# First stage of an adaLN trunk: the conditioning columns loaded in four wide groups and summed by rows on VectorE

## The chip, the cores and the metric

The kernel runs on one core of a Trainium2 chip. The metric is the time of one execution on the device in microseconds (us). Each version is judged by the median of several executions; one further execution is profiled.

## The reference, cut to what matters

One decoder layer over 256 tokens of width 2048, in float32. The change touches only how the first modulation and the first projections are computed:

```python
cond = jax.nn.silu(c)                                   # (1, 2048)
mod = (cond @ w_mod[l] + b_mod[l]).reshape(b, 6, 1, 2048)
h = rmsnorm(x, norm1_g[l]) * (1 + mod[:, 1]) + mod[:, 0]   # shift1 = mod 0, scale1 = mod 1
proj = h @ w_in[l]                                      # head groups A, B, C, D
...                                                     # mixers, w_out, gate1
h = rmsnorm(x, norm2_g[l]) * (1 + mod[:, 4]) + mod[:, 3]
x = x + mod[:, 5] * moe(h)                              # 16 experts, 2 chosen per token
return rmsnorm(x, final_g)
```

`w_mod` is 2048 x 12288. The first stage needs its columns 0 to 4095 only (shift1 and scale1), 33.6 MB, and the rows of `w_in` for the three column groups of head group D and the key/value columns of head group B, 14.7 MB.

## The kernel before

Everything that SyncE loads in the first two parts of the kernel is one list of items, `ITEMS`, made by `stream()` (L68). Items go through slots of 2 MB in SBUF: the first `NFIRST` = 24 items through six slots in turn, the later ones through four. SyncE (block from L293) goes through the list in order. Ahead of each item it waits until the last item in that slot is used (`used`, L250); the wait also holds up every item behind it. There are four kinds of items that matter here: `("cols", k)` is a column block of `w_mod` (128 columns of shift and the 128 of scale for the same channels, over all 2048 rows, in two transfers of 1 MB); `("first", j)` is 256 rows of `w_in` in the 1792 columns named above (two transfers, 1.5 MB and 256 KB); `("mod", r, k)` is 128 rows of 4096 later columns of `w_mod`; `("g", g, half)` is half a column group of `w_in`. The order at first is two column blocks, one `first`, eight times.

In the first stage there are 16 blocks of 128 channels. For each block k:

- ScalarE multiplies the first seven row tiles by `cond` (`multiply_cols`, L456), and VectorE the other nine (L1172, recorded under the helper's line L1126). Both write one buffer, `prod`. VectorE then sums the 16 row tiles with a strided reduction (L1177) into `red`.
- TensorE sums over partitions with two one-column matmuls against ones (`sum_cols`, L668).
- VectorE adds the bias, forms the factor and modulates block k of the transposed, normalised input (`finish_h1`, L1158 to L1164).
- TensorE runs the first projections of block k (`first_groups`, L678 to L687): eight products of 256 columns, two of 512, one of 256 and two of 128. Every float32 product shows as two matmul records.

`prod` is a single buffer, so block k + 1 is multiplied only once block k is reduced. TensorE's order is `sum_cols(k)`, `first_groups(k - 1)`. Ahead of this, ScalarE forms the sums of squares of x (L462), VectorE the diagonal of the reciprocal norms (L1153), and TensorE transposes x with it (L700) in four batches; the fourth goes into the banks of the first and waits for ScalarE's copy of it (L480). In ScalarE's program these copies stand behind nine small transfers that ScalarE issues (L466 to L476).

After the first stage (from L493, at 207.8 us) come the rest of the projections in the order of `STEPS` with the mixers between them, where VectorE also accumulates the 32 `mod` items (L1144), then the output projection, and from about 600 us the mixture of experts, 12 weight chunks of 2 MB for each of 16 experts.

Of the kernel before, what the change touches and what calls it, by code (L numbers as in the profile page):

```python
# [67 lines left out]
def stream():  # L68
# [5 lines left out]
    for j in range(KT // 2):  # L74
        items += [("cols", 2 * j), ("cols", 2 * j + 1), ("first", j)]
# [13 lines left out]
def trunk(nc, x, c, w_mod, b_mod, norm1_g, norm2_g, w_in, w_out, conv_a_w, gn_a, attn_sinks, gn_b,  # L89
# [3 lines left out]
    with ctx:  # L93
# [38 lines left out]
        ACT_TILES = 7  # L132
        prod = at(YT, KT, 2 * P)
        red = at(XG + 2072, NT, 2 * P)
# [115 lines left out]
        def used(it):  # L250

            if it[0] == "cols":
                return ev("cols_summed"), it[1] + 1
            return (mod_used, mod_no[it] + 1) if it[0] == "mod" else (proj_used, pe_no[it] + 1)
# [39 lines left out]
        def _(sp):  # L294
# [9 lines left out]
            for n, it in enumerate(ITEMS):  # L304
# [8 lines left out]
                elif it[0] == "cols":  # L313

                    dst = dst.rearrange("p (r m n) -> p r m n", m=2, n=P)
                    for m in range(2):
                        src = w_mod[0, :, m * D + it[1] * P:m * D + (it[1] + 1) * P]
# [114 lines left out]
        def _(act):  # L432
# [17 lines left out]
            def multiply_cols(k):  # L450

                w = arrived(act, ("cols", k)).rearrange("p (r n) -> p r n", n=2 * P)
                if k > 0:
                    act.wait_ge(ev("red_ready"), k)
                for r in range(ACT_TILES):
                    ins = nc.scalar.activation(prod[:, r, :], w[:, r, :], ACT.Copy, scale=cond[:, r:r + 1])  # L456
                ins.then_inc(ev("cols_multiplied"), 1)


# [5 lines left out]
            multiply_cols(0)  # L465
# [12 lines left out]
            for b in range(4):  # L478
                act.wait_ge(ev("xT"), b + 1)
                nc.scalar.activation(h1T[:, 4 * b:4 * b + 4, :], bank(2 * (b % 3), 2).rearrange("p (k n) -> p k n", n=SEQ),  # L480
                                     ACT.Copy).then_inc(ev("h1_raw"), 1)

# [3 lines left out]
            for k in range(1, KT):  # L486
                multiply_cols(k)
# [167 lines left out]
        def _(pe):  # L655
# [6 lines left out]
            def sum_cols(k):  # L662

                pe.wait_ge(ev("red_ready"), k + 1)
                if k > 0:
                    pe.wait_ge(ev("h1_ready"), k)
                for m in range(2):
                    ins = mm(bank(6)[:, m:m + 1], red[:, k % 2, m * P:(m + 1) * P], ones[:, 0:1],  # L668
                             start=True, stop=True)
                ins.then_inc(ev("cols_summed"), 1)  # L670
# [32 lines left out]
            pe.wait_ge(ev("cond_ready"), 1)  # L703
            sum_cols(0)
# [895 lines left out]
```

## Time and profile before

| | us |
|---|---|
| median of 3 executions (lowest, highest) | 1665.43 (1664.67, 1665.95) |
| profiled execution, its time | 1669.2 |
| profiled execution, span from first to last instruction | 1667.5 |
| TensorE busy in the span | 1513.2 (91%) |
| VectorE busy | 652.4 (39%) |
| ScalarE busy | 233.7 (14%) |

A busy time is a sum over instructions and says little about a stage. DMA share is the mean busy share of 16 DMA engines; it can pass 1 when packets overlap. The granted clock is a share of TensorE's full 2.4 GHz.

### The profile page before, as it was taken

Reading aid. Unit: us, or ns where it says so; the run is one execution under the profiler, and the core shown is the slowest. Engines: PE = TensorE matmul, PEld = TensorE weight load, DVE = VectorE, ACT = ScalarE, POOL = GpSimd, SP = SyncE. Lnnn points to the kernel's source line nnn. Section 1 sums busy time; section 2 is a strip of 40 time slices with the busy share of each in tenths; the row PEclk is TensorE's granted clock in tenths of the full one; section 3 lists DMA queues with packets and bytes.
Section 4 is the critical chain, followed back from the end, with each engine's and each line's share of the span. In section 5 each row is a group of like instructions: output and inputs, shape, how many; then the busy total and the mean of one; then the engine's idle time right before and its main releaser. Section 6 shows DMA issues by size and latency. Waiting matters only on the chain.

```text
span 1667.5 us, 18174 instructions
## 1 busy us (share of the span) xinstructions
PE 1513.2 (91%) x8030; PEld 936.8 (56%) x8030; DVE 652.4 (39%) x698; ACT 233.7 (14%) x444; POOL 13.9 (1%) x21
## 2 busy tenths in 40 slices
PE   2688899999999989999899898899999998999995
PEld 2566688788844555455355355355465553648543
DVE  3999836788676033221221221221112212202213
ACT  4222132211110112011011011011010110101102
POOL 2000000000000000000000000000000000000000
PEclk8788899999999989999999999999999999999998
DMA  9999767689888379999999999999969999986993
GB/s 285 290 280 291 273 249 306 245 339 353 315 335 329 110 299 375 410 412 414 412 411 414 413 410 405 413 408 405 372 243 360 391 414 412 411 343 247 408 397 162
DMA packets 189377, 573.63 MB, mean 344 GB/s; under 512 B 9782, under 2 KB 77514, under 8 KB 168138
## 3 DMA queue, kind: packets, MB, share of 16 engines
q1 hardware_dynamic: 183720, 566.33, 88.9%
q10 hardware_dynamic: 5540, 5.50, 1.0%
q8 instruction: 103, 1.69, 0.4%
q14 instruction: 14, 0.11, 0.0%
HBM read 569.71 MB, written 2.10 MB: 343 GB/s over the span
## 4 chain that ended last, share of the span: by engine, by line
PE 55%; DMA 25%; DVE 13%; ACT 5%; issue 1%; ACTq 1%; SPq 0%; DVEq 0%
PE ps L1005 23%; DMA mem<-in_moe_w_up 22%; PE ps L723 7%; DVE mem L1177 6%; PE ps L1029 6%; PE ps L931 5%; PE ps L954 4%; PE ps L1025 3%; DVE mem L1144 3%; ACT mem L456 3%; PE ps L976 2%; DVE mem L1126 2%; DMA mem<-in_w_out 1%; DMA mem<-in_w_in 1%; DVE mem L1255 1%
## 5 line engine op out<-in xcount | busy, mean ns | idle before, releaser
L1005 PE MATMUL ps<-mem 128*64 128x512 f32 (+1 forms) x2048 | 518.9, 606 | 50.9 <-DMA mem<-in_moe_w_up 50.8
L1005 PEld LDWEIGHTS ps<-mem 128*64 128x64 f32 (+1 forms) x2048 | 177.1, 146 | 359.3 <-issue 356.9
L1126 DVE TENSOR_TENSOR mem<-mem,ps 128x1024 f32<-128x1024 f32 x84 | 98.8, 1206 | 391.7 <-PE ps L976 216.6
L1126 DVE TENSOR_TENSOR mem<-ps,mem 128x512 f32<-128x512 f32 (+6 forms) x113 | 72.2, 676 | 351.3 <-PE ps L1029 205.2
L723 PE MATMUL ps<-mem 128*128 128x256 f32 x896 | 196.5, 380 | 3.3 <-DMA mem<-in_w_in 2.1
L1029 PE MATMUL ps<-mem 128*64 128x256 f32 x1792 | 198.0, 382 | 1.6 <-issue 1.6
L723 PEld LDWEIGHTS ps<-mem 128*128 128x128 f32 x896 | 169.5, 190 | 27.5 <-DMA mem<-in_w_in 2.3
L1029 PEld LDWEIGHTS ps<-mem 128*64 128x64 f32 x1792 | 130.6, 138 | 64.5 <-issue 3.1
L1144 DVE SCALAR_TENSOR_TENSOR mem<-mem 128x4096 f32<-128x4096 f32 x32 | 143.4, 4483 | 18.1 <-DMA mem<-in_w_mod 17.2
L630 ACT ACTIVATE mem<-ps 128x1024 f32<-128x1024 f32 x16 | 16.4, 1023 | 819.6 <-PE ps L1005 819.6
L954 PEld LDWEIGHTS ps<-mem 128*128 128x128 f32 x1024 | 118.5, 194 | 14.5 <-issue 14.5
L954 PE MATMUL ps<-mem 128*128 128x128 f32 x1024 | 122.4, 279 | 2.9 <-DVE mem L1457 2.9
L931 PE MATMUL ps<-mem 128*128 128x512 f32 x256 | 116.0, 613 | 2.7 <-DMA mem<-in_w_out 2.7
L1177 DVE TENSOR_REDUCE mem<-mem 128x256 f32<-128x4096 f32 x16 | 114.0, 7126 | 9.8 <-ACT mem L456 9.3
L1126 DVE TENSOR_TENSOR mem<-mem 128x512 f32<-128x512 f32 (+7 forms) x120 | 100.8, 858 | 6.9 <-ACT mem L531 3.1
L931 PEld LDWEIGHTS ps<-mem 128*128 128x128 f32 x256 | 50.0, 198 | 64.6 <-issue 63.6
L678 PE MATMUL ps<-mem 128*128 128x256 f32 x256 | 82.6, 494 | 0.0
L976 PE MATMUL ps<-mem 64*128 64x256 f32 (+1 forms) x512 | 71.2, 389 | 1.9 <-issue 1.1
L678 PEld LDWEIGHTS ps<-mem 128*128 128x128 f32 x256 | 64.1, 256 | 12.8
L976 PEld LDWEIGHTS ps<-mem 64*128 64x128 f32 (+1 forms) x512 | 53.0, 187 | 32.3 <-issue 27.3
L456 ACT ACTIVATE mem<-mem 128x256 f32<-128x256 f32 x112 | 46.4, 495 | 104.1 <-DVE mem L1177 104.1
L1462 DVE COPY mem<-ps 128x512 f32<-128x512 f32 x16 | 11.1, 692 | 125.4 <-PE ps L964 125.4
(240 smaller groups left out, 746.4 us busy)
## 6 DMA issues: line engine op xcount, KB each, us to landing
mem<-in_moe_w_gate SPq DMA_DIRECT2D x64, 2048.0 KB, 17.2
mem<-in_moe_w_up SPq DMA_DIRECT2D x64, 2048.0 KB, 18.3
mem<-in_moe_w_down SPq DMA_DIRECT2D x64, 2048.0 KB, 21.0
mem<-in_w_mod SPq DMA_DIRECT2D x32, 2048.0 KB, 8.6
mem<-in_w_mod SPq DMA_DIRECT2D x32, 1024.0 KB, 11.1
mem<-in_w_in SPq DMA_DIRECT2D x14, 2048.0 KB, 13.4
mem<-in_w_out SPq DMA_DIRECT2D x8, 2048.0 KB, 12.8
mem<-in_w_in SPq DMA_DIRECT2D x8, 1536.0 KB, 6.4
```

The source lines that it names most:

```text
L456: ins = nc.scalar.activation(prod[:, r, :], w[:, r, :], ACT.Copy, scale=cond[:, r:r + 1])
L678: mm(ps[:, m * SEQ:(m + 1) * SEQ], w[:, m * P:(m + 1) * P], h1T[:, k, :], start=(k == 0 and m % 2 == 0), stop=(k == KT - 1 and m % 2 == 1) ...
L723: ins = mm(two[:, m * SEQ:(m + 1) * SEQ], w[:, kk, m * P:(m + 1) * P], h1T[:, k, :], start=(k == 0 and m % 2 == 0), stop=(k == KT - 1 and ...
L931: ins = mm(bank(2 * (n % 2) + t), yT[:, kt, t * P:(t + 1) * P], w[:, kk, :], start=(half == 0 and kk == 0), stop=(half == 1 and kk == 7))
L954: ins = mm(o, x1[:, t, kt * P:(kt + 1) * P], pos1h[:, t, :], start=(t == 0), stop=(t == NT - 1))
L976: ins = mm(bank(b + h)[:, t * 256:(t + 1) * 256], pgT[e % 2][rows, 2 * h + t, :], y_sb[rows, c0:c0 + 256], start=True, stop=True)
L1005: ins = mm(o, x0, ws[m][:, kk, hf * 512:(hf + 1) * 512], start=(kt == 0), stop=(kt == KT - 1))
L1025: ins = mm(bank(own(e) + n4)[:, cs], hidT[:, f, XH * h:XH * h + P], wc, start=(f == 0 and h == 0), stop=(f == 7 and h == 1), skip_group_ch ...
L1029: ins = mm(bank(own(e) + n4)[XH * h:XH * h + XH, cs], hidT[:, f, 0:XH], wc, start=(f == 0), stop=(f == 7))
L1126: return V.tensor_tensor(o, a, b, op)
L1144: V.scalar_tensor_tensor(acc[r], w, cond[:, k:k + 1], acc[r], ALU.mult, ALU.add).then_inc(mod_used, 1)
L1177: V.reduce_sum(red[:, k % 2, :], prod.rearrange("p r n -> p n r"), AX).then_inc(ev("red_ready"), 1)
```

## The change

`stream()` now lists four groups: four `("cols", g, i)` items, then two `first` items. An item of group g holds 512 + 512 columns and 512 rows (i selects the rows), so a row of a transfer is 512 floats where it was 128; the bytes are the same and there are still two transfers of 1 MB per item. A slot of columns is free once VectorE has read it (`cols_used`), not once TensorE has summed. VectorE does the whole accumulation: for each 128-row tile one instruction over 1024 columns, the first of a group a multiplication, the other 15 a multiply-add into `accg`, which has two halves used in turn. TensorE sums a group over partitions with eight one-column matmuls in the order sum, then four `first_groups`. VectorE finishes four blocks at once. ScalarE's `multiply_cols` is gone, and its four copies of the transposed x now stand ahead of its nine small transfers.

```diff
-    for j in range(KT // 2):
-        items += [("cols", 2 * j), ("cols", 2 * j + 1), ("first", j)]
+    for g in range(KT // 4):
+        items += [("cols", g, i) for i in range(4)] + [("first", 2 * g), ("first", 2 * g + 1)]
...
-        ACT_TILES = 7
-        prod = at(YT, KT, 2 * P)
-        red = at(XG + 2072, NT, 2 * P)
+        accg = at(YT, 2, 1024)
...
             if it[0] == "cols":
-                return ev("cols_summed"), it[1] + 1
+                return ev("cols_used"), 4 * it[1] + it[2] + 1
...
-                    dst = dst.rearrange("p (r m n) -> p r m n", m=2, n=P)
+                    dst = dst.rearrange("p (r m n) -> p r m n", m=2, n=4 * P)
                     for m in range(2):
-                        src = w_mod[0, :, m * D + it[1] * P:m * D + (it[1] + 1) * P]
+                        src = w_mod[0, it[2] * 4 * P:(it[2] + 1) * 4 * P, m * D + it[1] * 4 * P:m * D + (it[1] + 1) * 4 * P]
...
-            multiply_cols(0)
+            for b in range(4):
+                act.wait_ge(ev("xT"), b + 1)
+                nc.scalar.activation(h1T[:, 4 * b:4 * b + 4, :], bank(2 * (b % 3), 2).rearrange("p (k n) -> p k n", n=SEQ),
+                                     ACT.Copy).then_inc(ev("h1_raw"), 1)
...
-            for k in range(1, KT):
-                multiply_cols(k)
...
+            def sum_cols(g):
+
+                pe.wait_ge(ev("cols_used"), 4 * g + 4)
+                for kk in range(4):
+                    for m in range(2):
+                        c0 = m * 4 * P + kk * P
+                        ins = mm(bank(6)[:, 2 * kk + m:2 * kk + m + 1], accg[:, g % 2, c0:c0 + P], ones[:, 0:1],
+                                 start=True, stop=True)
...
-            pe.wait_ge(ev("cond_ready"), 1)
-            sum_cols(0)
             pe.wait_ge(ev("h1_raw"), 4)
-            for k in range(1, KT):
-                sum_cols(k)
-                first_groups(k - 1)
-            first_groups(KT - 1)
+            for g in range(KT // 4):
+                sum_cols(g)
+                for k in range(4 * g, 4 * g + 4):
+                    first_groups(k)
...
+            def finish_h1(g):
+
+                dve.wait_ge(ev("cols_summed"), g + 1)
+                four = mod1[:, 8 * g:8 * g + 8].rearrange("p (k m) -> p k m", m=2)
+                link(tt(four, bank(6)[:, 0:8].rearrange("p (k m) -> p k m", m=2),
+                        b1.rearrange("p (m k) -> p k m", m=2)[:, 4 * g:4 * g + 4, :], ALU.add))
+                link(V.scalar_tensor_tensor(a1[:, 4 * g:4 * g + 4], four[:, :, 1], 1.0,
+                                            cols[:, c_n1 + 4 * g:c_n1 + 4 * g + 4], ALU.add, ALU.mult))
+                dve.wait_ge(ev("h1_raw"), g + 1)
+                for k in range(4 * g, 4 * g + 4):
+                    V.tensor_scalar(h1T[:, k, :], h1T[:, k, :], a1[:, k:k + 1], mod1[:, 2 * k:2 * k + 1],
+                                    ALU.mult, ALU.add).then_inc(ev("h1_ready"), 1)
+
+            for g in range(KT // 4):
+
+                a = accg[:, g % 2, :]
+                for i in range(4):
+                    w = arrived(dve, ("cols", g, i)).rearrange("p (r n) -> p r n", n=1024)
+                    for r in range(4):
+                        k = 4 * i + r
+                        if k == 0:
+                            ins = V.tensor_scalar(a, w[:, r, :], cond[:, k:k + 1], None, ALU.mult)
+                        else:
+                            ins = V.scalar_tensor_tensor(a, w[:, r, :], cond[:, k:k + 1], a, ALU.mult, ALU.add)
+                        if r < 3:
+                            link(ins)
+                    ins.then_inc(ev("cols_used"), 1)
+                    dve.wait_ge(ev("cols_used"), 4 * g + i + 1)
+                finish_h1(g)
```

## Rows read from the trace of the kernel before

**Rows 1.** The page, span in 40 slices of 41.7 us: TensorE, its clock, DMA rate

```profile
PE   2688899999999989999899898899999998999995
PEclk8788899999999989999999999999999999999998
GB/s 285 290 280 291 273 249 306 245 339 353 315 335 329 110 299 375 410 412 414 412 411 414 413 410 405 413 408 405 372 243 360 391 414 412 411 343 247 408 397 162
```

**Rows 2.** Chain that ended last, 161 to 223 us: start us, us, what

```profile
161.52 2.91 ACT mem L456 x7
...
164.64 7.14 DVE mem L1177
...
171.86 2.91 ACT mem L456 x7
...
207.83 1.03 ACT mem L493
208.90 14.08 PE ps L723 x64
```

**Rows 3.** TensorE in order of time: start, us, instructions [idle before <-releaser]

```profile
18.94 7.45 PE L700 MATMUL ps<-mem 128*128 128x128 f32 x48 [8.22 <-DVE mem L1153]
...
48.34 0.99 PE L668 MATMUL ps<-mem 128*128 128x1 f32 x4 [11.45 <-DVE mem L1164]
49.19 5.83 PE L678 MATMUL ps<-mem 128*128 128x256 f32 x16
...
58.71 0.58 PE L668 MATMUL ps<-mem 128*128 128x1 f32 x4 [1.10 <-DVE mem L1164]
59.15 3.70 PE L678 MATMUL ps<-mem 128*128 128x256 f32 x16
...
193.34 0.88 PE L668 MATMUL ps<-mem 128*128 128x1 f32 x4 [1.95 <-DVE mem L1164]
194.07 5.08 PE L678 MATMUL ps<-mem 128*128 128x256 f32 x16
...
201.58 3.62 PE L678 MATMUL ps<-mem 128*128 128x256 f32 x16
...
207.18 0.61 PE L687 MATMUL ps<-mem 128*128 128x128 f32 x4
```

**Rows 4.** Windows: length, busy of PE, PEld, DVE, ACT, POOL, clock, DMA share, GB/s

```profile
49.00:50.00 1.00, 1.00 (x4) 0.91 (x5) 1.00 (x1) 1.00 (x4) 0.00 (x0) 0.50 1.16 321
54.00:55.00 1.00, 1.00 (x6) 0.90 (x5) 1.00 (x1) 0.00 (x0) 0.00 (x0) 1.00 1.08 276
96.00:108.00 12.00, 10.08 (x37) 7.24 (x36) 11.89 (x6) 2.90 (x7) 0.00 (x0) 0.86 1.18 290
424.00:431.00 7.00, 7.00 (x34) 6.18 (x33) 5.04 (x2) 0.00 (x0) 0.00 (x0) 1.00 1.00 400
476.00:508.00 32.00, 31.21 (x77) 14.11 (x76) 23.00 (x15) 2.35 (x2) 0.00 (x0) 1.00 1.02 411
```

**Rows 5.** VectorE, in order of time and one line: the prices of its instructions

```profile
192.40 0.15 DVE L1126 TENSOR_TENSOR mem<-ps,mem 128x2 f32<-128x2 f32 x1
192.58 0.16 DVE L1160 SCALAR_TENSOR_TENSOR mem<-mem 128x1 f32<-128x1 f32 x1
...
338.87 0.69 DVE L1274 TENSOR_SCALAR mem<-mem 128x1024 f32<-128x1024 f32 x1
...
L1574 DVE SCALAR_TENSOR_TENSOR mem<-mem x4: 1280/1280/1285, 1659.2 to 1662.8; 128x1024 f32<-128x1024 f32 x4
```

**Rows 6.** SyncE's waits (total us, times, longest), and one issue group of the page

```profile
SPq L338 <- PE ps L723: 216.7, 14, 30.8
...
SPq L324 <- PE ps L687: 39.4, 6, 7.8
...
mem<-in_w_in SPq DMA_DIRECT2D x8, 1536.0 KB, 6.4
```

**Rows 7.** ScalarE's queue, start us, us: the longest small transfer it issues

```profile
23.34 5.44 ACTq L468 DMA_DIRECT2D mem<-in_dt_bias  x1
```

More of the change, by code:

```diff
@@ L448, in _ @@
             nc.scalar.activation(cond, cols[:, 0:16], ACT.Silu).then_inc(ev("cond_ready"), 1)
[L450 to L457, printed above, removed]
             act.wait_ge(ev("x_in"), 16)
@@ L476, in _ @@
             act.dma_start(acc[2][0:1, :], b_mod[:, 8192:12288]).then_inc(ev("bias_in2"), 16)
[L478 to L481, printed above, removed]
             dest = {G_DQ: (dq, 0.125), G_DK: (dk, 1.0), G_DV: (dv, 1.0), G_XS: (xraw[:, 0:4, 3:], 1.0),
@@ L660, in _ @@
             tr(bank(6)[:, P:P + 32], params_b[0:32, :], ident[0:32, 0:32]).then_inc(ev("params_T"), 1)
[L662 to L669, printed above, removed]
+            def sum_cols(g):
[5 more added lines that the diff above has]
+                                 start=True, stop=True)
                 ins.then_inc(ev("cols_summed"), 1)
@@ L1153, in _ @@
                 V.tensor_scalar(diag[:, t, :], ident, rs[:, t:t + 1], None, ALU.mult).then_inc(ev("diag_ready"), 1)
-            def finish_h1(k):
-                dve.wait_ge(ev("cols_summed"), k + 1)
-                link(tt(mod1[:, 2 * k:2 * k + 2], bank(6)[:, 0:2], b1.rearrange("p (m k) -> p k m", m=2)[:, k, :],
-                        ALU.add))
-                link(V.scalar_tensor_tensor(a1[:, k:k + 1], mod1[:, 2 * k + 1:2 * k + 2], 1.0,
-                                            cols[:, c_n1 + k:c_n1 + k + 1], ALU.add, ALU.mult))
-                if k % 4 == 0:
-                    dve.wait_ge(ev("h1_raw"), k // 4 + 1)
-                V.tensor_scalar(h1T[:, k, :], h1T[:, k, :], a1[:, k:k + 1], mod1[:, 2 * k:2 * k + 1], ALU.mult, ALU.add)\
-                 .then_inc(ev("h1_ready"), 1)
@@ L1167, in _ @@
-            for k in range(KT):
-                w = arrived(dve, ("cols", k)).rearrange("p (r n) -> p r n", n=2 * P)
-                if k > 0:
-                    dve.wait_ge(ev("red_ready"), k)
-                link(tt(prod[:, ACT_TILES:, :], w[:, ACT_TILES:, :],
-                        over_cols(cond[:, ACT_TILES:], KT - ACT_TILES, 2 * P), ALU.mult))
-                dve.wait_ge(ev("cols_multiplied"), k + 1)
-                if k > 1:
-                    dve.wait_ge(ev("cols_summed"), k - 1)
-                V.reduce_sum(red[:, k % 2, :], prod.rearrange("p r n -> p n r"), AX).then_inc(ev("red_ready"), 1)
-                if k > 0:
-                    finish_h1(k - 1)
@@ L1180, in _ @@
-            finish_h1(KT - 1)
+            def finish_h1(g):
[9 more added lines that the diff above has]
+                                    ALU.mult, ALU.add).then_inc(ev("h1_ready"), 1)
```

## The prediction

> **What bounds the kernel now.** I read the page first, to see which parts have which limit. From about slice 16 to the end the DMA rate stands at 405 to 415 GB/s in most slices, while the first five slices, up to 208 us, show 273 to 291 GB/s and, from the third on, a TensorE that is 80 to 90% busy at a clock of 0.8 [rows 1]. So the first stage is neither at the DMA rate that the kernel reaches elsewhere nor at TensorE's own speed. The chain of waits says what it is at: it alternates, block after block, between ScalarE's seven multiplications (2.91 us) and VectorE's reduction (7.14 us), with one small instruction of VectorE between them; from one block to the next it is 171.86 - 161.52 = 10.34 us [rows 2]. Sixteen such blocks are 165 us of the 207.8 us at which the stage ends with the first copy behind the projections [rows 2]. TensorE only fills the gaps: a step of `first_groups` at full clock takes from 201.58 to 207.18 + 0.61 = 207.79, 6.2 us [rows 3], and 16 of them would be 99 us.
>
> Two things wait behind that chain. TensorE idles about 2 us ahead of each sum [rows 3]. And SyncE waits six times, 39.4 us in all, at a `first` item because TensorE has not used the one before it in that slot [rows 6].
>
> The clock has two levels here. At 49 us, after an idle time of 11.45 us, the granted clock is 0.50 (1.2 GHz), five us later it is 1.00 (2.4 GHz) [rows 3, 4]. That gives three prices of a step: 6.2 us at full clock; from 194.07 to 201.58, 7.5 us, after an idle time of 1.95 us; from 49.19 to 58.71 - 1.10, 8.4 us, after the long one. After an idle time of 1.10 us the work from 59.15 on ran at full clock (16 records in 3.70 us against 5.08 and 5.83) [rows 3].
>
> **The change part by part.** *Removed.* ScalarE's 112 multiplications, VectorE's wide multiplications, and the strided reduction, so the whole 10.34 us loop. Nothing else waited for ScalarE here.
>
> *VectorE's new work.* An instruction of the very form that is added (scalar_tensor_tensor, 128x1024 in float32, SBUF to SBUF) takes 1.28 us, and a 1024-wide tensor_scalar 0.69 us [rows 5]. Each new one waits for the one before; such a wait shows as 0.03 us, from 192.55 to 192.58 [rows 5]. A group is 0.69 + 15 x 1.28 + 16 x 0.03 = 20.4 us, its last item 5.2 us. Against 4 x 10.34 = 41.4 us VectorE has half its load, and it is no longer the bound after group 0. (The Trainium skill, "VectorE: DVE Perf Modes", section on the TRN2 errata, gives 58 + 1024 cycles at 0.96 GHz, 1.13 us, for such an instruction; a group would then be about 2.3 us shorter. The row has the very form and decides.)
>
> *The column transfers.* The bytes stay: 8.39 MB of columns and 3.67 MB of `first` per group, 12.06 MB. The rows of a transfer grow from 512 bytes to 2 KB. Where the old form fills the queue the rate is 290 GB/s at a DMA share of 1.18: the engines are full at a low rate. With w_out (also rows of 2 KB) and later w_mod rows the rate is 411 GB/s over 32 us [rows 4]. That price is not shown for this very pattern, so its bounds are 290 and 411 GB/s; I take 411, because between 476 and 508 us about half the bytes (w_out) come in rows of just this length, at share 1.02. From issue to landing there is more than the bytes: 1.5 MB take 6.4 us [rows 6] against 3.8 us by rate, so about 2 us are added to a landing. An item is then 5.1 us, a `first` item 4.5 us.
>
> *TensorE.* The eight one-column products of a group replace eight in four sums. Two take 0.44 us at full clock (58.71 to 59.15) and 0.85 us at half clock (48.34 to 49.19) [rows 3], so a group's sum is 1.8 or 3.4 us. It is no longer hidden: TensorE does it ahead of the group's own steps, and then waits for VectorE's three instructions, from 192.40 to TensorE's start at 193.34, 0.94 us [rows 3, 5]. A group costs TensorE 1.8 + 0.94 + 7.5 + 3 x 6.2 = 28.8 us when nothing is late.
>
> *Order on ScalarE.* The copies of the transposed x now precede the small transfers, whose slowest holds the queue for 5.44 us [rows 7]. The fourth transpose batch no longer comes late, and all is ready near 30 us. This is worth nothing by itself, as VectorE needs until 39 us for group 0. The small transfers move into 30 to 45 us; their takers (the dt part, first `mod` item) come much later. They may slow the columns by a few us then, hidden by group 1's slack of about 5 us (below).
>
> *The waits of SyncE's queue.* A `first` item of group g waits for TensorE to end half of group g - 1, the second one for its end, and behind it in SyncE's list stand the columns of group g + 1. That is the wait that takes the place of the old one.
>
> **The sum, in time from the start.** Transposes and VectorE's start stay at 18.9 us [rows 3]. Group 0's columns land by about 8 + 8.39 MB / 411 GB/s + 2 = 30 us, but VectorE needs 18.9 + 20.4 = 39.3. Sum at half clock after the idle time, 42.7; first modulation, 43.6; steps 8.4 + 3 x 6.2 = 27.0, end 70.6. Group 1: its columns came long before (cols at about 60, VectorE done near 66), so 70.6 + 28.8 = 99.4. Group 2: its columns stood behind a `first` item released at 70.6, so 10.22 MB / 411 GB/s = 24.9, landed at 97.5; last item on VectorE 5.2, 102.7; TensorE has idled 3.3 us, so I take the sum at half clock, 3.4; 0.94; 26.1; end 133.1. Group 3: the queue ran on without a gap (95.5 + 8.9 for two `first` items + 20.4 + 2 = 126.8), VectorE done at 132.0, before TensorE, so 133.1 + 28.8 = 161.9 us. Before it was 207.8: a gain of 45.9 us.
>
> **What becomes of it.** Behind the stage SyncE waits for TensorE at each weight (14 times, 216.7 us) [rows 6]: that stage is held by its own slots and steps, and the experts by DMA at about 410 GB/s [rows 1] from wherever they start. Both shift as blocks if the four slots are as full at the stage's end as before. They are: behind the last `first` item, issued at 133 us, come four items of 5.1 us, landed by about 160 us, and the fourth is needed only one half column group (14.08 us, rows 2's last line) after the first. So the gain reaches the end whole. The profiled execution would go from 1669.2 (span 1667.5) to 1623.3 us; the median of the runs lies 3.8 us below the profiled one, at 1665.4, so 1619.5 us.
>
> **The rivals.**
>
> *Transfers stay at 290 GB/s*: the engines are held by something other than row length. For it: share 1.18 says the engines are full already. Against: the windows with longer rows show 400 and 411 at a lower share, 1.00 and 1.02 [rows 4]. The queue then runs without a gap, 41.6 us per group; group 3's columns land at 8 + 3 x 41.6 + 28.9 + 2 = 163.7, and VectorE 5.2, sum and wait 4.3, steps 26.1 end the stage at 199.3: gain 8.5, 1657 us. The Trainium skill, "DMA: Bandwidth & Descriptors", Specifications, puts line rate at transfers of 512 bytes and more; by that rule rows of 512 bytes are at full rate already and longer ones bring none, so this case would follow. The 290 against 411 GB/s speaks against it.
>
> *A rate halfway, 350 GB/s*: group 2's columns land at 101.8 and group 3's at 136.2, so the stage ends at about 170: gain 38, 1628 us. With the sums of all groups at half clock or a second slow step in each, 3 to 6 us more.
>
> *The next stage gives part back*, because its slots are not full: at 160 us they are full 2 us before the end, so a loss needs a queue 5 us or more late. Perhaps 10 us of the gain would go, 1630 us.
>
> *Slower: TensorE stays at half clock through the stage*, as its gaps now come with a run of one-column products. A step costs 6.2 us more; from the eighth step of 16 at half clock (45.9 / 6.2 = 7.4) the kernel is slower. All 16 of 12.4 us end the stage at 43.6 + 16 x 12.4 + 3 x 4.3 = 255 us, 47 us later than before: 1712 us. For it: the clock did drop after the idle times of 2 us that I read. Against: five us after the long idle time it was back at 1.00 [rows 4], and the new groups are 26 us of unbroken work.
>
> **How the numbers follow.** Chances: forecast 0.74; halfway rate or slower sums and steps, 1626 to 1637, 0.12; gain partly given back 0.05; 290 GB/s 0.05; half clock 0.02; better than the range 0.02. The likeliest one's bounds: if the clock never drops and the queue is never late, 2.2 + 3 x 1.3 + 5 us less, 1609; at 350 GB/s with slow sums 1632. The range is 1609 to 1634, with at most 2 in 10 outside. 0.2% of this kernel, 3.3 us, is what a measurement tells from no change. Every case but the half clock gains more: faster 0.97, within 0.2% 0.01, slower 0.02.
>
> **What the profile after would show.** The first copy behind the projections near 162 us; a slice of the old columns' time at about 400 GB/s; VectorE's instructions at 1.28 us; TensorE idle for about 1 us in each group between sum and steps, about 3 us more ahead of group 2, little ahead of 1 and 3; SyncE waiting for TensorE at `first` items near 70 us. I am wrong if the rate with 2 KB rows of these columns is well below 400, if the clock stays at 0.50 beyond the first step of a group, or if TensorE's first wait in the next stage is for a weight.

## The result, and the profile after

The changed kernel takes 1625.28 us (median of 4 runs, 1621.18 to 1626.67), the kernel before 1665.69 us beside it (4 runs, 1664.67 to 1666.69): a ratio of 0.9753, with a 95% interval of 0.9736 to 0.9770, a gain of 40.4 us. The forecast was 1619.5 us; the time lies in its range of 1609 to 1634.

The page, span of 1622.3 us in 40 slices of 40.6 us: TensorE, its clock, DMA rate.

```profile
PE   2989999999999999989989989989999998999995
PEclk9889999999999999999999999999999999999998
GB/s 359 332 391 358 230 317 250 361 315 356 303 331 198 185 373 410 414 413 410 414 412 411 414 412 411 414 412 397 342 234 398 389 413 415 409 326 257 394 414 149
```

The first four slices now stand at 332 to 391 GB/s, where they had 280 to 291 [rows 1]. From the seventeenth slice on the two kernels look much alike.

The chain that ended last, 86 to 180 us: start, us, what.

```profile
86.67 14.39 DMA mem<-in_w_mod
101.15 1.29 DVE mem L1160
...
116.91 15.03 DMA mem<-in_w_mod
...
137.34 1.96 PE ps L652 x16
...
164.75 1.03 ACT mem L477
165.83 14.08 PE ps L705 x64
```

The alternation of ScalarE and VectorE [rows 2] is gone. The last releasers are now the landings of w_mod columns, four instructions of VectorE behind them, and then TensorE alone until the first copy at 164.75 us. Before, that copy stood at 207.83, so the stage is 43.1 us shorter. From the copy to the end of the span it is 1457.6 us, against 1459.7 before, so the rest moved as a block, within 2 us. (The spans differ by 45.2 us, more than the medians, because the profiled execution before lay 3.5 us above its median and the one after 1.2 below its own.)

TensorE in order of time: start, us, instructions [idle before <-releaser].

```profile
39.28 3.54 PE L652 MATMUL ps<-mem 128*128 128x1 f32 x16 [11.44 <-DVE mem L1160]
43.80 6.59 PE L662 MATMUL ps<-mem 128*128 128x256 f32 x16 [0.97 <-DVE mem L1147]
...
71.19 1.95 PE L652 MATMUL ps<-mem 128*128 128x1 f32 x16
...
106.45 3.58 PE L652 MATMUL ps<-mem 128*128 128x1 f32 x16 [6.50 <-DVE mem L1160]
...
137.34 1.95 PE L652 MATMUL ps<-mem 128*128 128x1 f32 x16 [0.18 <-DVE mem L1160]
140.26 3.72 PE L662 MATMUL ps<-mem 128*128 128x256 f32 x16 [0.97 <-DVE mem L1147]
...
146.41 3.62 PE L662 MATMUL ps<-mem 128*128 128x256 f32 x16
```

These answer to [rows 3]. The four sums start at 39.3, 71.2, 106.5 and 137.3 us. The one real wait is the 6.50 us ahead of group 2's sum. A full-clock step is 146.41 - 140.26 = 6.15 us.

VectorE's group of the page, and its issue group for SyncE (KB each, median us from issue to landing).

```profile
L1160 DVE SCALAR_TENSOR_TENSOR mem<-mem 128x1024 f32<-128x1024 f32 x60 | 77.1, 1285 | 7.3 <-DMA mem<-in_w_mod 5.5
...
mem<-in_w_mod SPq DMA_DIRECT2D x32, 1024.0 KB, 14.7
```

Windows of the first stage: length, busy of PE, PEld, DVE, ACT, POOL, clock, DMA share, GB/s.

```profile
40.00:60.00 20.00, 19.02 (x72) 15.14 (x72) 11.46 (x14) 0.00 (x0) 0.00 (x0) 0.76 1.11 356
68.00:72.00 4.00, 3.93 (x21) 2.68 (x19) 3.07 (x3) 0.00 (x0) 0.00 (x0) 1.00 0.12 43
74.00:75.00 1.00, 0.89 (x2) 0.80 (x3) 1.00 (x4) 0.00 (x0) 0.00 (x0) 0.50 0.98 399
79.00:80.00 1.00, 1.00 (x4) 0.50 (x4) 0.00 (x0) 0.00 (x0) 0.00 (x0) 1.00 1.04 391
76.00:100.00 24.00, 23.95 (x101) 18.05 (x99) 13.90 (x12) 0.00 (x0) 0.00 (x0) 0.98 1.05 389
108.00:132.00 24.00, 23.02 (x93) 18.10 (x94) 16.59 (x18) 0.00 (x0) 0.00 (x0) 0.86 1.05 390
```

In two stretches of unbroken column transfers the rate is 389 and 390 GB/s at a share of 1.05; with rows of 512 bytes it was 290 at 1.18 [rows 4]. Between 40 and 60 us, with the small transfers in the queue, it is 356. From 68 to 72 us the DMA engines are nearly idle (share 0.12). The clock is 0.50 at 74 us, behind the one-column products and the gap of 0.98 us that follows them, and 1.00 at 79 us.

SyncE's queue at that gap, and its two waits that answer to [rows 6].

```profile
59.05 0.37 SPq L322 DMA_DIRECT2D mem<-in_w_in  x1
...
71.15 0.37 SPq L322 DMA_DIRECT2D mem<-in_w_in  x1
...
72.08 17.18 SPq L316 DMA_DIRECT2D mem<-in_w_mod  x8
```

```profile
SPq L336 <- PE ps L705: 218.4, 14, 37.4
...
SPq L322 <- PE ps L671: 39.8, 5, 11.2
```

The second `first` item of group 1 is released at 71.15, when TensorE ends group 0, and the eight column transfers of group 2 stand behind it. The next stage's waits are what they were (218.4 us against 216.7).

ScalarE and its queue (ACTq), 27 to 51 us.

```profile
27.87 1.02 ACT L455 ACTIVATE mem<-ps 128x1024 f32<-128x1024 f32 x1 [0.76 <-PE ps L684]
...
28.30 9.71 ACTq L458 DMA_DIRECT2D mem<-in_router_w  x1
38.03 12.04 ACTq L459 DMA_DIRECT2D mem<-in_dt_bias  x1
```

The dt_bias transfer, which held ScalarE's queue for 5.44 us before [rows 7], now holds it for 12.04. Its last copy of the transposes had been issued by then.

### The profile page after: what moved, and what is told of

Its sections match the earlier page's. It is cut to its first block, busy times and chain, and to the rows that moved or that the text cites. A ratio compares the mean times of both kernels' runs of the same rounds, so it can differ in the third digit from the quotient of the medians.

```text
span 1622.3 us, 18025 instructions
## 1 busy us (share of the span) xinstructions
PE 1492.0 (92%) x8030; PEld 920.8 (57%) x8030; DVE 575.3 (35%) x706; ACT 187.7 (12%) x332; POOL 13.9 (1%) x21
## 4 chain that ended last, share of the span: by engine, by line
PE 60%; DMA 26%; DVE 8%; ACT 2%; SPq 2%; issue 1%; DVEq 0%; ACTq 0%
PE ps L987 24%; DMA mem<-in_moe_w_up 23%; PE ps L705 7%; PE ps L913 6%; PE ps L1011 6%; PE ps L936 4%; PE ps L1007 3%; DVE mem L1126 3%; PE ps L662 2%; PE ps L958 2%; DVE mem L1160 2%; DMA mem<-in_w_mod 2%; SPq L316 2%; DVE mem L1108 1%; DMA mem<-in_w_in 1%
## 5 line engine op out<-in xcount | busy, mean ns | idle before, releaser
L1108 DVE TENSOR_TENSOR mem<-ps,mem 128x512 f32<-128x512 f32 (+5 forms) x101 | 70.5, 739 | 361.0 <-PE ps L1011 205.5
L705 PE MATMUL ps<-mem 128*128 128x256 f32 x896 | 196.5, 380 | 1.5 <-ACT mem L477 1.1
L705 PEld LDWEIGHTS ps<-mem 128*128 128x128 f32 x896 | 169.4, 190 | 25.9 <-ACT mem L477 1.3
L936 PEld LDWEIGHTS ps<-mem 128*128 128x128 f32 x1024 | 118.4, 194 | 14.5 <-issue 14.5
L614 ACT ACTIVATE mem<-ps 128x1024 f32<-128x1024 f32 x16 | 16.4, 1024 | 818.6 <-PE ps L987 818.6
L913 PEld LDWEIGHTS ps<-mem 128*128 128x128 f32 x256 | 50.3, 199 | 65.2 <-issue 64.6
L1160 DVE SCALAR_TENSOR_TENSOR mem<-mem 128x1024 f32<-128x1024 f32 x60 | 77.1, 1285 | 7.3 <-DMA mem<-in_w_mod 5.5
L662 PE MATMUL ps<-mem 128*128 128x256 f32 x256 | 64.3, 408 | 3.9 <-DVE mem L1147 3.9
L1108 DVE TENSOR_TENSOR mem<-mem 128x512 f32<-128x512 f32 (+6 forms) x104 | 59.9, 596 | 6.7 <-ACT mem L515 3.1
L662 PEld LDWEIGHTS ps<-mem 128*128 128x128 f32 x256 | 51.7, 207 | 11.7 <-DVE mem L1147 4.2
L1007 PE MATMUL ps<-mem 128*128 128x256 f32 x256 | 55.6, 379 | 0.0
```

Source lines behind the costliest of these rows:

```text
L662: mm(ps[:, m * SEQ:(m + 1) * SEQ], w[:, m * P:(m + 1) * P], h1T[:, k, :], start=(k == 0 and m % 2 == 0), stop=(k == KT - 1 and m % 2 == 1) ...
L705: ins = mm(two[:, m * SEQ:(m + 1) * SEQ], w[:, kk, m * P:(m + 1) * P], h1T[:, k, :], start=(k == 0 and m % 2 == 0), stop=(k == KT - 1 and ...
L913: ins = mm(bank(2 * (n % 2) + t), yT[:, kt, t * P:(t + 1) * P], w[:, kk, :], start=(half == 0 and kk == 0), stop=(half == 1 and kk == 7))
L936: ins = mm(o, x1[:, t, kt * P:(kt + 1) * P], pos1h[:, t, :], start=(t == 0), stop=(t == NT - 1))
L1007: ins = mm(bank(own(e) + n4)[:, cs], hidT[:, f, XH * h:XH * h + P], wc, start=(f == 0 and h == 0), stop=(f == 7 and h == 1), skip_group_ch ...
L1108: return V.tensor_tensor(o, a, b, op)
```

## The experiments

"Stage end" below is the first copy behind the projections. Every kernel was timed beside the kernel before on the same chip, whose medians there were 1665.3 to 1666.0 us.

### Do the longer rows carry the gain? (e1_rows512)

The changed kernel, each 1 MB column transfer cut into four of 128 columns:

```diff
-  sp.dma_start(dst[:, :, m, :], src.rearrange("(r p) n -> p r n", p=P)).then_inc(slot_full[slot], 16)
+  for q in range(4):
+      sp.dma_start(dst[:, :, m, q*P:(q+1)*P], src[:, q*P:(q+1)*P].rearrange("(r p) n -> p r n", p=P))...
```

> The changed kernel with one thing undone: each 1 MB column transfer is cut into four that fetch rows of 512 bytes, into the same places. Everything on the engines stays. Theory (row length carries the DMA rate): the rate falls from 387 to about 290 GB/s, 12.06 MB per group take 41.6 us, group 3's columns land near 164 us and the stage ends near 199 us instead of 164.8: about 1659 us. Rival (the old loop on ScalarE and VectorE was the whole loss, rows of 512 bytes are long enough): 1625 us as before this edit, at most 3 us more for the extra issues.

Measured: 1651.38 us (1649.49 to 1652.92, 4 runs), ratio 0.9912 (0.9897 to 0.9927), stage end 191.47. A window of its trace, and TensorE's sums:

```profile
128.00:150.00 22.00, 22.00 (x90) 16.97 (x89) 11.26 (x10) 0.00 (x0) 0.00 (x0) 0.93 1.12 290
```

```profile
45.97 3.54 PE L654 MATMUL ps<-mem 128*128 128x1 f32 x16 [18.25 <-DVE mem L1162]
84.57 3.57 PE L654 MATMUL ps<-mem 128*128 128x1 f32 x16 [6.94 <-DVE mem L1162]
122.50 3.57 PE L654 MATMUL ps<-mem 128*128 128x1 f32 x16 [6.77 <-DVE mem L1162]
160.88 3.58 PE L654 MATMUL ps<-mem 128*128 128x1 f32 x16 [7.41 <-DVE mem L1162]
```

The same columns in 512-byte rows fall back to 290 GB/s, and TensorE then waits 7 us ahead of the sums of groups 1 to 3. That costs 26.1 us of time and 26.7 us of stage. So row length carries 26 of the 40.4 us. The groups are 38.3 us apart ((160.88 - 45.97) / 3), not the 41.6 of the rival in the prediction: 8.39 MB of columns at 290 GB/s and 3.67 MB of `first` rows at 390 are 28.9 + 9.4 = 38.3 us. The rival had put 290 on all 12.06 MB. This run also cuts each transfer into four of 256 KB, but the kernel before had 512-byte rows in transfers of 1 MB and the same 290 GB/s [rows 4], so it is the row and not the size of a transfer.

### Was VectorE's loop the only bound of the old kernel? (e2_before_half)

The kernel before, with half of the row tiles multiplied and reduced; all transfers stay.

```diff
-        ACT_TILES = 7
+        ACT_TILES = 3
-                link(tt(prod[:, ACT_TILES:, :], w[:, ACT_TILES:, :], ...
+                link(tt(prod[:, ACT_TILES:8, :], w[:, ACT_TILES:8, :], ...
-                V.reduce_sum(red[:, k % 2, :], prod.rearrange("p r n -> p n r"), AX)
+                V.reduce_sum(red[:, k % 2, :], prod[:, 0:8, :].rearrange("p r n -> p n r"), AX)
```

> The kernel before the change, with only the first 8 of 16 row tiles of the columns multiplied and summed (ScalarE 3, VectorE 5), so half of the column sum is left out; all transfers stay. The loop falls from 10.34 to about 5.3 us per block. If the loop alone held the old stage: TensorE becomes the bound at about 7 us per block and the stage ends near 150 us, about 1608 us. If rows of 512 bytes at 290 GB/s stood right behind it (41.6 us for four blocks against 41.4 of the loop): the stage ends near 190 us, about 1648 us.

Measured: 1639.98 us (1635.71 to 1642.02, 4 runs), ratio 0.9840 (0.9821 to 0.9858), stage end 180.03. Its chain near the end, and ScalarE's largest wait in the stage:

```profile
138.54 14.47 DMA mem<-in_w_mod
153.03 1.50 DVE mem L1126
...
180.03 1.03 ACT mem L493
```

```profile
ACT mem L456 <- DMA mem<-in_w_mod: 95.1, 12, 10.9
```

With its vector work halved, the old order gains 25.4 us against the kernel before beside it, and then waits for w_mod. Its sums settle at 38.1 us for four blocks (120.95 to 159.04), which is what the transfers in 512-byte rows allow (38.3 in e1), against 41.4 of the loop. That difference is some 13 us over the stage. The rest comes from the front, where columns had already landed and the halved loop catches up (its sums are 6.5 us apart from 53.77 to 73.26 us), and from a shorter end. So taking away the loop alone did not bring 40 us. The other single change, rows of 2 KB under the old loop, was not run; that it would bring little is argued from the loop's 41.4 us.

The comparison with e1 shows what coarse groups cost against this kernel. Both read 512-byte rows. In e1 the last columns land at 155.5 us (VectorE's last four instructions start at 155.58), and the stage ends 36.0 us later, because a group leaves a VectorE item of 5.3 us, a sum of 3.6, and four steps for the end. In e2 the landing at 153.03 is that of the last block but one; the last block's columns are taken up at 160.21, and the stage ends only 19.8 us later. So e1 loses about 16 us behind the last landing, in part because e2's vector work is halved, and wins back about 5 ahead of it, as one `first` item fewer (1.83 MB) stands before the last columns. Timed, 11.4 us lie between the two.

### Is ScalarE's place in the order worth nothing? (e4_scalar_order, e11_before_scalar)

e4 is the changed kernel with the four copies put back behind the small transfers:

```diff
-            for b in range(4):
-                act.wait_ge(ev("xT"), b + 1)
-                nc.scalar.activation(h1T[:, 4 * b:4 * b + 4, :], ...).then_inc(ev("h1_raw"), 1)
             act.dma_start(wdt, ...)
             ... (eight more small transfers)
+            for b in range(4):
+                ... (the same copies)
```

> The changed kernel with ScalarE's four copies of the transposed x put back behind its small transfers. The prediction costs this move at nothing: the last copy ends near 38 us, TensorE's first sum has to wait for VectorE until 39.3 us anyway, so 1625 us within 2 us. Rival: the copies end after 40 us and every group starts later by that, up to 5 us slower, 1630 us; or the small transfers, now early, free the columns of group 1 and group 2 from them and it is up to 3 us faster.

Measured: 1635.33 us (1633.72 to 1636.80, 5 runs), ratio 0.9817 (0.9804 to 0.9831), stage end 173.84. ScalarE with its queue, and TensorE, in order of time:

```profile
17.06 6.07 ACTq L454 DMA_DIRECT2D mem<-in_router_w  x1
...
23.16 15.75 ACTq L455 DMA_DIRECT2D mem<-in_dt_bias  x1
...
42.63 2.85 ACT L467 ACTIVATE mem<-ps 128x1024 f32<-128x1024 f32 x3 [24.43 <-issue]
```

```profile
43.71 3.42 PE L685 MATMUL ps<-mem 128*128 128x128 f32 x16 [17.34 <-ACT mem L467]
48.25 1.97 PE L653 MATMUL ps<-mem 128*128 128x1 f32 x16 [1.11 <-ACT mem L467]
```

It costs 10.0 us. The theory missed, and the rival had the right mechanism (copies that end after 40 us) at half the size. The two small transfers hold ScalarE's queue for 6.07 and 15.75 us, the first copy cannot run until 42.63, TensorE's fourth batch of transposes waits 17.34 us for it, and group 0's sum starts at 48.25 instead of 39.28. The price of the issue was not that of the trace before: the same transfer took 5.44 us there [rows 7].

The Trainium skill ("DMA: Bandwidth & Descriptors", section "Issuing engines are not separate DMA queues") says that DMAs of all engines interleave on the same 16 engines, and that the sequencer time of an issue is usually small beside the transfer. The first half agrees: with the small transfers among them the columns come at 356 GB/s, without them at 387 (e9, below). The second does not hold here: of the 25.9 us from the issue of dt_bias to its landing in this run, the issue took 15.75.

e11 changes only ScalarE's order, on the kernel before: the copies go ahead of the small transfers, and these go behind the last block's multiplications, much later than in the changed kernel.

```diff
+            (the four copies of the transposed x)
+            for k in range(1, KT):
+                multiply_cols(k)
             act.dma_start(wdt, ...)
             ... (the other small transfers; copies and multiply_cols no longer behind them)
```

> The kernel before the change with ScalarE's order alone moved: its four copies of the transposed x stand ahead of the nine small transfers, and these stand behind the last multiplication of the columns. Theory (from the run that undid this order in the changed kernel and lost 10 us): the second block's multiplications no longer wait for small transfers and copies, which held them from 28.5 to 37.5 us, so the loop begins 7 to 9 us earlier: about 1657 us. Rival (the old loop had its own cover, the transfers of 512-byte rows hold the first blocks): within 3 us of 1665.

Measured: 1656.66 us (1654.49 to 1657.79, 6 runs), ratio 0.9951 (0.9937 to 0.9965), stage end 198.01, so 9.1 us from order alone. VectorE's reduction of the second block, and the issue of dt_bias:

```profile
32.35 7.00 DVE L1177 TENSOR_REDUCE mem<-mem 128x256 f32<-128x4096 f32 x1 [1.34 <-ACT mem L456]
```

```profile
182.38 1.61 ACTq L479 DMA_DIRECT2D mem<-in_dt_bias  x1
```

The second block's reduction is done at 39.35 us; each later block follows at the old 10 us pace. Of the 9.8 us by which the stage is shorter, 8.1 are at the front (the second sum starts at 40.21 instead of 48.34), where ScalarE's multiplications had waited behind the small transfers and the copies. The other 1.7 are at the end, where the last two steps follow a shorter idle time (0.80 us instead of 1.95) and both run at full clock.

What sets the price of that issue? Over all runs dt_bias held ScalarE's queue for 1.61 to 19.36 us. The 1.61 is this run, with the DMA engines at a share of 0.38 (44 GB/s). But a busy DMA alone is not the whole of it: at shares of 1.04 to 1.24 it took 4.8 to 6.3 us among columns in 512-byte rows (before, e1, e2), 7.6 and 11.5 among rows of 1 KB (e12, e13), and 11.3 to 19.4 among rows of 2 KB or more in transfers of 1 MB or more (after, e3 to e6, e9, e14), yet 3.9 among rows of 2 KB in transfers of 512 KB (e8). No run takes these apart, so why the issue is long remains open.

### What holds the new stage? (e3, e5, e6, e8, e9)

Each changes one of the parties to the new stage. e3_order puts the first two column items of groups 2 and 3 ahead of the second `first` item of the group before:

```diff
-        items += [("cols", g, i) for i in range(4)] + [("first", 2 * g), ("first", 2 * g + 1)]
+        items += [("cols", g, i) for i in range(0 if g < 2 else 2, 4)] + [("first", 2 * g)]
+        if g in (1, 2):
+            items += [("cols", g + 1, 0), ("cols", g + 1, 1)]
+        items += [("first", 2 * g + 1)]
```

(The slots stay as they were: four for the columns, two for the `first` items.)

> The changed kernel with only the list of transfers reordered: the first two column items of groups 2 and 3 stand ahead of the second w_in item of the group before, instead of behind it. Theory (the queue's wait at that item makes group 2's columns late): the gap of the DMA at 66 to 72 us goes, group 2's sum starts about 6.5 us earlier and at full clock (1.6 us less), the stage ends near 156.5 us, 1617 us. Rival (the total of bytes holds the stage, the gap is made up elsewhere): within 2 us of 1625.

Measured: 1621.18 us (1618.86 to 1623.69, 5 runs), ratio 0.9735 (0.9721 to 0.9748), stage end 163.53. Group 2's sum starts at 102.39, 4.1 us earlier, after an idle time of 2.74 us instead of 6.50. 1.2 us of it are left at the stage's end, so the theory (156.5) missed; the time lies midway between the theory's and the rival's. The sum of group 3 still starts 4.0 us earlier, but the first step behind it takes 8.6 us (136.61 to 145.18) where it took 6.15. The granted clock is 0.50 at 136 us, behind the sum and its gap, and 1.00 again at 142.

```profile
136.61 6.15 PE L666 MATMUL ps<-mem 128*128 128x256 f32 x16 [0.97 <-DVE mem L1151]
```

The medians differ by 4.1 us, but the intervals of the two ratios touch (0.9721 to 0.9748 against 0.9736 to 0.9770), so the timed gain is likely and not certain.

e5_early_item lets VectorE sum its first item ahead of the reciprocal and the diagonal:

```diff
+            sum_item(0, 0)
             dve.wait_ge(ev("rms1"), 1)
             ... (reciprocal, diagonal)
             for g in range(KT // 4):
-                for i in range(4):
+                for i in range(1 if g == 0 else 0, 4): sum_item(g, i)
```

> The changed kernel with VectorE's first item of columns (four of 64 instructions) ahead of the reciprocal norms and the diagonal, so that VectorE starts when the item lands, near 14 us, and not at 18.6 us. Theory (group 0 is held by VectorE alone, 18.6 + 20.4): group 0's sum starts about 4.5 us earlier, the second w_in item of group 1 is released as much earlier, and the stage ends 3 to 4.5 us earlier: about 1621.5 us. Rival (group 0 is held by its transfers): no change, 1625 us; or the diagonal comes up to 1 us late and nothing is won.

Measured: 1625.88 us (1623.80 to 1626.55, 5 runs), ratio 0.9764 (0.9751 to 0.9778), stage end 166.78: nothing gained. Group 0's sum starts 2.4 us earlier (36.87), and TensorE gives them back at once as an idle time ahead of group 1's sum, whose last item waits for its columns:

```profile
65.55 5.25 DVE L1153 SCALAR_TENSOR_TENSOR mem<-mem 128x1024 f32<-128x1024 f32 x4 [0.90 <-DMA mem<-in_w_mod]
```

```profile
70.85 1.95 PE L652 MATMUL ps<-mem 128*128 128x1 f32 x16 [2.81 <-DVE mem L1153]
```

e6_half_vector lets VectorE sum only two of the four row tiles of each item; e8_half_bytes reads only half of each item's rows and uses them twice.

```diff
 e6
-                    for r in range(4):
+                    for r in range(2):
 e8
-   sp.dma_start(dst[:, :, m, :], src...)                   # 4 row tiles
+   sp.dma_start(dst[:, 0:2, m, :], src[0:2 * P]...)        # 2 row tiles, each used twice
```

> The changed kernel with VectorE accumulating only two of the four row tiles of each item, so half of the column sum is left out; transfers and TensorE's work stay. VectorE needs 10.1 us per group and not 20.4. Theory (VectorE holds only group 0 and the last item behind the landing elsewhere): group 0's sum starts near 33 us, 6 us earlier; the DMA then runs on without its gap at 68 to 72 us, groups 2 and 3 start their sums near 99.5 and 130 us; stage end near 159, about 1619 us. Rival (VectorE is still the bound of every group): 10 us less per group, stage end below 140 us, under 1600 us.

> The changed kernel with each column item loading only its first 256 of 512 rows (half the column bytes, 16.8 MB less); VectorE does all its instructions, on the loaded rows twice, so the column sum is another one. Theory (groups 2 and 3 wait for bytes, group 0 for VectorE): no wait ahead of group 2, stage end = 71.1 + 3 x 28.9 = 157.8, about 1618 us. Rival (TensorE's sums, steps and half-clock spells hold it, not bytes): stage end stays near 163, 1623 us. If transfers held every group, it would end before 145 us.

Measured: e6 1600.46 us (1597.94 to 1604.12, 4 runs), ratio 0.9616 (0.9597 to 0.9636); e8 1573.70 us (1569.57 to 1575.88, 4 runs), ratio 0.9441 (0.9424 to 0.9458). These times can't be read as prices of the stage, which ends at 162.67 and 162.68, only 2.1 us earlier. The rest is in the experts. TensorE's products there for a tile of 128 tokens (one row each of after, e6; e8 has none):

```profile
L987 PE MATMUL ps<-mem 128*128 128x512 f32 x256 | 111.8, 595 | 0.5 <-DMA mem<-in_moe_w_up 0.5
```

```profile
L987 PE MATMUL ps<-mem 128*128 128x512 f32 x128 | 55.9, 595 | 0.3 <-DMA mem<-in_moe_w_up 0.3
```

With other column sums the router fills the experts differently: 256, 128 and none of these products. The time outside the stage (median less stage end) fell by 22.7 and 49.5 us with them. e2 has 256, as before and after have, so its time stands.

What the two say of the stage: with half of VectorE's work, group 0's sum starts at 33.56 instead of 39.28, but in group 1 the vector items wait for columns as in e5 (its sum starts at 68.00 after 2.49 us idle). With half of the column bytes, group 1 runs as before, and group 2's sum, at 102.29, waits for VectorE: its first item arrives only at 81.67, behind SyncE's wait, and 20.6 us of sums follow. With either party relieved the stage is held by another and ends only 2.1 us earlier. The ends that the two theories had (159 and 157.8) were not reached; for e8 the rival's 163 came out.

e9_late_small sends seven of the small transfers only when VectorE has used all columns:

```diff
             (four copies, then the two b_mod transfers)
+            act.wait_ge(ev("cols_used"), 16)
             act.dma_start(wdt, ...)
             ... (the other small transfers)
```

> The changed kernel with seven of ScalarE's nine small transfers issued only once all column items are summed (137 us); the two of b_mod stay early. Theory: between 40 and 60 us the rate is 387 GB/s and not 357, so group 1's columns land about 1.5 us earlier, which is hidden behind TensorE, and the gap at 68 to 72 us grows by as much: no change, 1625 us within 1.5 us. Rival: the many tiny pieces cost more than that in the queue, 3 us or more faster; or issued late they hold ScalarE's queue past 164 us and delay the first copy, slower by some us.

Measured: 1624.82 us (1621.29 to 1626.78, 5 runs), ratio 0.9753 (0.9737 to 0.9769), stage end 167.02: no change in time. The rate from 40 to 60 us rises from 356 to 387 GB/s, and group 2's sum is still at 106.08 after 6.70 us idle: what these transfers cost the columns was hidden, as the prediction had it. But the first copy runs at 167.02, 2.3 us later. TensorE's projections end at 166.28, some 1.6 us later, as the first step of group 3 takes 7.8 us here and not 6.15; the other 0.7 us are ScalarE, whose queue is still issuing small transfers.

### Smaller groups (e12_groups8, e13_groups8_early)

e12 has eight groups of 256 + 256 columns (rows of 1 KB), two column items and one `first` item each; e13 adds e5's edit.

```diff
-    for g in range(KT // 4):
-        items += [("cols", g, i) for i in range(4)] + [("first", 2 * g), ("first", 2 * g + 1)]
+    for g in range(KT // 2):
+        items += [("cols", g, i) for i in range(2)] + [("first", g)]
```

> The changed kernel with eight groups of 256 + 256 columns instead of four of 512 + 512: rows of 1 KB, items of 1024 rows, two items and one w_in item per group, VectorE's instructions 512 wide (128 of them, 0.7 us each), four one-column products per group. If the rate stays near 387 GB/s: the last columns land near 125 to 130 us and only two steps follow them, first group starts near 35 us; stage end 146 to 152, 1606 to 1612 us. If rows of 1 KB run midway between 290 and 387 (about 340): columns land near 141, stage end about 161, 1622 us. If they run at 290: end near 185, 1645 us.

> The kernel of eight groups with, besides, VectorE's first item ahead of the reciprocal norms and the diagonal. If the total of bytes holds the later groups (as the same edit on four groups gave nothing, 1625.9 against 1625.3 us): the same as eight groups alone within 2 us. If VectorE or TensorE holds them: 3 to 5 us faster.

Measured: e12 1620.41 us (1618.22 to 1623.15, 5 runs), ratio 0.9732 (0.9717 to 0.9747), stage end 163.56; e13 1621.51 us (median of 6, lowest 1618.42; one of the six took 3443.4 us and is left out of the ratio), ratio 0.9735 (0.9719 to 0.9750), stage end 164.53. A window of e12:

```profile
66.00:148.00 82.00, 74.06 (x299) 56.59 (x300) 64.12 (x100) 0.00 (x0) 0.00 (x0) 0.90 1.08 366
```

Columns and `first` rows together arrive at 366 GB/s. Group 0's sum starts at 31.28 instead of 39.28, and only two steps follow the last sum; against that the queue is slower and the later groups follow each other every 16.6 us. It ends where e3 does. The early item of e13 adds nothing, as in e5.

### All together (e14_order_early_late)

e3's order, e5's early item and e9's late small transfers in one kernel.

> The changed kernel with three edits together: the transfers reordered as in e3_order, VectorE's first item ahead of the diagonal as in e5_early_item, seven small transfers late as in e9_late_small. Theory (with the queue never idle the bytes set the stage: 8 us + 44.6 MB at 387 GB/s = 123, plus about 2 to land): last columns land near 125 to 127 us instead of 128.0, sum near 131, four steps behind it, stage end 159 to 162: 1617 to 1620 us. Rival (the idle times ahead of the sums only move, with a half-clock step behind each): the same as e3_order, 1621 us.

Measured: 1619.65 us (1614.91 to 1623.10, 5 runs), ratio 0.9711 (0.9691 to 0.9730), with the stage end at 159.88. Its interval lies wholly below that of the changed kernel (0.9736 to 0.9770): 5.6 us faster. It overlaps that of e3 (0.9721 to 0.9748), so a gain over e3 alone is not shown by the times. Its chain and its TensorE at the end of the stage:

```profile
109.66 15.21 DMA mem<-in_w_mod
...
137.75 19.36 ACTq L468
...
159.88 1.03 ACT mem L482
```

```profile
157.04 0.61 PE L676 MATMUL ps<-mem 128*128 128x128 f32 x4
160.96 14.26 PE L710 MATMUL ps<-mem 128*128 128x256 f32 x57 [3.31 <-ACT mem L482]
```

Group 3's last columns land at 124.87. All that the queue carries up to there is 4 x 8.39 + 3 x 3.67 = 44.6 MB; at 390 GB/s, started at 8 us and landed 2 us later, it is 124.4 us. So the queue runs without a gap. From 8 to 125 us it moves 392 GB/s. The reordering alone (e3) closes the gap too (share 1.06 over the same time), but moves 383 GB/s with the small transfers among the columns, and lands its last columns at 127.92. Then a new wait appears: TensorE is done at 157.65, but the first copy stands behind the late small transfers until 159.88. 2.2 us are left there; a kernel that issues them elsewhere was not run.

## Why the prediction was right, and where not

**VectorE's new work.** Right: 15 instructions of 1285 ns and one shorter, from 18.6 to 39.1 us; a last item of 5.25 us against 5.2. The Trainium skill ("VectorE: DVE Perf Modes", section on the TRN2 errata) also has (N + 151) / 0.96 ns for a float32 tensor_tensor. By it 1024 elements would take, as an estimate, 1.22 us. The form here took 1.285.

**The stage, group by group.** TensorE's schedule, predicted and measured:

| | predicted us | after us |
|---|---|---|
| group 0's sum starts | 39.3 | 39.28 |
| group 0 to group 1's sum | 31.3 | 31.9 |
| group 1's work | 28.8 | 28.8 |
| idle ahead of group 2 | 3.3 | 6.5 |
| group 2's work | 30.4 | 30.7 |
| idle ahead of group 3 | 0 | 0.2 |
| group 3's work | 28.8 | 27.4 |
| first copy | 161.9 | 164.75 |

Sums at 3.54 and 1.95 us, the 0.97 us of VectorE between sum and steps, and steps of 6.05 to 6.15 us are as forecast. The first step of group 0 took 9.0 us instead of 8.4. It is not always slow: behind gaps of 0.98 and 0.97 us it took 7.5 us in group 1 and 6.15 in group 3, which is the 1.4 us gained there. That was luck: e3 and e9 have 8.6 and 7.8 us at that place.

**The column transfers.** The mis-sized term of the sum. It was put at 411 GB/s and measured 389 to 390. The 411 was read where about half the bytes came in 2 KB rows and the rest in w_mod rows of 16 KB; whether that is the difference, no run shows. So group 2's 10.22 MB take 26.2 us instead of 24.9. They also start 1.5 us later than assumed, as group 0 is 0.6 us longer and two w_in transfers are issued ahead of them. Together with 0.9 us more to the landing they arrive at 101.15 instead of 97.5, and TensorE idles 3.2 us longer. e3 takes most of this wait away and brings the later sums to 102.39 and 133.32, where the prediction had 102.7 and 133.1. That the rate would leave 290 at all was the step that mattered, and e1 shows it: 26.1 us.

**ScalarE's order.** Wrong. "This is worth nothing by itself" rested on VectorE needing until 39 us for group 0, with the issue of a small transfer at its old 5.44 us. Behind the small transfers the last copy would have ended at 48.2 us (e4), not before 39. e4 shows 10.0 us and e11, on the old kernel, 9.1. The forecast time didn't suffer, as it was made with the copies where the change puts them; but the gain was given to the wrong part. Taken in this order, the 40.4 us are some 9 for ScalarE's order (e11), about 5 for the replaced loop (from e11 at 1656.7 to e1 at 1651.4), and some 26 for row length (e1). The shares depend on the order: halving the loop first brings 25.4 us (e2). The loop's 5 us are small because they are what is left once ScalarE's late start is mended, the 512-byte transfers stand behind, and the coarse groups lengthen the end (e1 against e2).

**SyncE's wait.** Right: near 70 us (71.15), with a DMA gap in front of it and group 2's columns behind it.

**What becomes of it.** Right: no part of the 43.1 us is seen given back. From the first copy to the end it is 1457.6 us, and 1455.2 to 1461.5 in the ten experiments that keep the routing, against 1459.7 before.

**From the stage to the median.** The median lies 5.8 us above the forecast, and this is the other mis-sized term. The profiled execution was forecast at 1623.3 us and took 1624.08: a stage 2.9 us later, a rest 2.1 us shorter. The other 5.0 us lie between profile and median. The forecast took 3.8 us off, as if the new profiled execution would lie as far above its median as the old one, but it lay 1.2 us below. Which execution is profiled is chance, and so is that near hit of 0.8 us.

**The rivals.** 290 GB/s and half clock did not occur. The clock fell to 0.50 behind the sums and gaps of groups 0, 1 and 2 and not behind those of group 3; in groups 1 and 2 it was back at 1.00 five us later (79 and 116 us), in group 0, behind 11.44 us of idle time, it was still 0.68 from 49 to 50 us. The rate lay between the forecast and the halfway case.

## What to carry to other kernels

When two bounds stand close together (here a 41 us vector loop and 38 us of short-row transfers for the same four blocks), price a change by both: relieving one brings only what lies between them and what the front and the end of the stage add (25 of 40 us here). Do not price the issue of a small DMA by its old duration, which here went from 5.4 to 15.8 us, and do not leave a compute engine's urgent work behind it. Coarser groups buy longer rows at the cost of a longer tail behind the last landing: count both. A gain read between two profiled executions also carries the distance of each to its median (here 3.5 us above and 1.2 below).

## What the runs showed of the hardware

In float32 loads of this kernel the rate goes with the contiguous row: 290 GB/s with 512 bytes (share 1.12 to 1.18), 366 with 1 KB mixed with longer ones (1.08), 389 to 390 with 2 KB (1.05). With 512 bytes it is the same for transfers of 1 MB (before) and of 256 KB (e1). The Trainium skill ("DMA: Bandwidth & Descriptors", section "Why small descriptors are slow (HBM only)") names a fixed cost of about three cycles for each packet besides its 32-byte beats, and 32 bytes of descriptor data. The direction agrees. By these figures, as an estimate, 512-byte rows would reach some 84% of the rate of 2 KB rows (16 of 19 cycles and 512 of 544 bytes, against 64 of 67 and 2048 of 2080); e1 against the changed kernel shows 290 / 390 = 74%.

One small transfer, dt_bias spread over the partitions, held ScalarE's queue for 1.6 to 19.4 us, least beside an almost idle DMA (share 0.38) and most beside loads in long rows; what sets it is open.
